# Forgetting attention in a two-block kernel: order of copies, splits and bank releases, and the forget row as two rounded rows

**Profiler page.** The page is one execution under the profiler, slowest core; times in us unless marked ns, Lnnn a source line. Parts: engine busy times, 40 slices in busy tenths (PEclk is TensorE's granted clock), DMA queues, the critical chain, the costliest instruction groups (busy, mean ns, idle before and its releaser), DMA issues.

```text
span 2146.4 us, 27668 instructions
## 1 busy us (share of the span) xinstructions
PE 2103.7 (98%) x11290; PEld 1714.2 (80%) x11290; DVE 992.2 (46%) x1344; ACT 686.6 (32%) x962; POOL 407.4 (19%) x286
## 2 busy tenths in 40 slices
PE   9999999999999999999999999899999999999998
PEld 7876688888878998888888878787877788888886
DVE  5346758437254336526625343722433554332335
ACT  6356633132123332314222222524333233212221
POOL 2000017838901101001781000200000210000001
PEclk9999999999999999999999999999999999999999
DMA  6210025534522332222553222122121223322321
GB/s 219 79 60 21 21 89 166 187 122 156 164 86 81 95 93 79 84 103 86 172 177 106 97 83 96 60 89 79 57 63 41 77 79 99 104 87 95 98 98 59
DMA packets 138985, 209.46 MB, mean 98 GB/s; under 512 B 5306, under 2 KB 114040, under 8 KB 138872
## 3 DMA queue, kind: packets, MB, share of 16 engines
q1 hardware_dynamic: 129904, 180.89, 26.0%
q0 software_dynamic: 6912, 25.17, 3.6%
q10 hardware_dynamic: 2056, 1.76, 0.3%
HBM read 205.70 MB, written 2.10 MB: 97 GB/s over the span
## 4 chain that ended last, share of the span: by engine, by line
PE 91%; DVE 4%; ACT 3%; POOL 1%; issue 1%; POOLq 0%; ACTq 0%; DVEq 0%
PE ps L1920 26%; PE ps L1922 26%; PE ps L1921 26%; PE ps L2301 1%; PE ps L2290 1%; PE ps L1962 1%; PE ps L2313 1%; PE ps L1954 1%; POOL rstd L591 1%; PE ps L2421 1%; PE ps L1955 1%; PE ps L2515 1%; PE ps L2492 1%; PE ps L2493 1%; DVE x_lo L1325 1%
## 5 line engine op out<-in xcount | busy, mean ns | idle before, releaser
L1281 DVE TENSOR_TENSOR w_lo<-w_raw,w_hi 128x2048 fp32r<-128x2048 f32 x161 | 373.7, 2321 | 587.6 <-ACT w_hi L697 587.6
L1920 PE MATMUL ps<-x_hi,w_hi 128*128 128x512 f32 x1248 | 502.6, 403 | 5.3 <-ACT v_ab L1166 3.9
L1922 PE MATMUL ps<-x_hi,w_lo 128*128 128x512 f32 x1248 | 493.3, 395 | 0.0
L1921 PE MATMUL ps<-x_lo,w_hi 128*128 128x512 f32 x1248 | 492.9, 395 | 0.0
L697 ACT ACTIVATE w_hi<-w_raw 128x2048 fp32r<-128x2048 f32 x162 | 309.7, 1912 | 523.5 <-PE ps L1922 414.5
L1920 PEld LDWEIGHTS ps<-x_hi,w_hi 128*128 128x128 f32 x1248 | 236.3, 189 | 71.4 <-issue 14.4
L1922 PEld LDWEIGHTS ps<-x_hi,w_lo 128*128 128x128 f32 x1248 | 235.3, 189 | 55.6
L1921 PEld LDWEIGHTS ps<-x_lo,w_hi 128*128 128x128 f32 x1248 | 235.7, 189 | 51.7 <-issue 0.5
L1920 PE MATMUL ps<-w_hi,h_hi 128*128 128x512 f32 x688 | 272.6, 396 | 1.3 <-DVE col_bias L1643 1.3
L1921 PE MATMUL ps<-w_lo,h_hi 128*128 128x512 f32 x688 | 272.1, 396 | 0.0
L1922 PE MATMUL ps<-w_hi,h_lo 128*128 128x512 f32 x688 | 272.1, 395 | 0.0
(11 more groups left out here) (348 smaller groups left out, 2708.3 us busy)
## 6 DMA issues: line engine op xcount, KB each, us to landing
w_raw<-in_ffn_w SPq DMA_DIRECT2D x64, 1024.0 KB, 5.4
ada_w<-in_w_ada POOLq DMA_DIRECT2D x48, 512.0 KB, 4.1
w_raw<-in_w_ffn_in SPq DMA_DIRECT2D x22, 1024.0 KB, 5.1
w_raw<-in_w_in SPq DMA_DIRECT2D x20, 1024.0 KB, 5.2
w_raw<-in_o_w_in SPq DMA_DIRECT2D x16, 1024.0 KB, 5.7
w_raw<-in_w_ffn_out SPq DMA_DIRECT2D x11, 1024.0 KB, 4.8
w_raw<-in_e_w_in SPq DMA_DIRECT2D x9, 1024.0 KB, 5.2
w_raw<-in_o_w_out SPq DMA_DIRECT2D x8, 1024.0 KB, 4.9
```

The lines of the kernel that those rows point to most:

```text
L1281: nc.vector.tensor_tensor(w_lo[:, slot, :], w_raw[:, slot, :], w_hi[:, slot, :].bitcast(F32), ALU.subtract).then_inc(w_lo_ready, 1)
L1920: nc.tensor.matmul(dst, a_hi, b_hi, start=start, stop=False)
L1921: nc.tensor.matmul(dst, a_hi, b_lo, start=False, stop=False)
L1922: return nc.tensor.matmul(dst, a_lo, b_hi, start=False, stop=stop_)
```

**Starting point.**

- median of 3 runs: 2147.79 us (2147.04 to 2149.18)
- profiled execution, its own time: 2148.23 us
- its span in the profile: 2146.4 us
- PE (TensorE) busy: 2103.7 us, 98%
- DVE (VectorE) busy: 992.2 us, 46%
- ACT (ScalarE) busy: 686.6 us, 32%
- entry of the attention, 1467.5 to 1483.5 us: PE busy 12.13 of 16.00 us, granted clock 0.79
- forgetting units, 1577.6 to 1675.0 us: PE busy 97.40 of 97.40 us, granted clock 1.00
- its end, 1697.8 to 1713.3 us: PE busy 13.11 of 15.50 us, granted clock 0.89

**Reference program.**

```python
def token_mixer(h, w_in, b_forget, w_up_a, w_up_b, w_out):
    z = h @ w_in
    qa, ka, va, qb, kb, vb, fz, gza, gzb = jnp.split(z, SPLIT_POINTS, axis=-1)
    ya = dilated_mixture(qa, ka, va) @ w_up_a
    yb = forgetting_attention(qb, kb, vb, fz, b_forget) @ w_up_b
    merged = jax.nn.sigmoid(gza) * ya + jax.nn.sigmoid(gzb) * yb
    return merged @ w_out

def forgetting_attention(qb, kb, vb, f_logit, b_forget):   # 4 heads of 64
    ...
    log_f = jax.nn.log_sigmoid(f_logit + b_forget)
    F = jnp.cumsum(log_f, axis=1).transpose(0, 2, 1)
    ...
        s = jnp.einsum('bqhd,bkhd->bhqk', qi, k).astype(jnp.float32) * scale
        s = s + (Fi[..., :, None] - F[..., None, :])
        s = jnp.where(kpos[None, :] <= qpos[:, None], s, -jnp.inf)
        p = jax.nn.softmax(s, axis=-1)
```

**Change tried.** ScalarE makes the last two far copies, then both exponentials, then the weight split. VectorE makes two maxima ahead of its split. TensorE's first filler steps wait for three far copies and the fourth is waited for behind them. At the end VectorE frees the banks ahead of its split, and makes the rests `mg_lo` of chunks 2 to 7 behind all gate products. The forget row is kept as a rounded row and its rounded rest, on partitions 0 to 3 and 32 to 35 of a tile that is zero elsewhere, and added by one fp32r matmul over 128 partitions.

```diff
+        f_pick = sb("f_pick", [P, 4], F32R)
...
+        f_two = place("f_two", [P, SEQ], W_ + 2, F32R)
...
+            take_far(2)
+            take_far(3)
+            exp_scores(0)
+            act.wait_ge(far_turned, 4)
+            exp_scores(1)
             n = S["s_small"].first + 1
             split_hi(n, n % 2, loaded(n), S["s_va"].done + 6)
-            take_far(2)
-            exp_scores(0)
-            take_far(3)
-            act.wait_ge(far_turned, 4)
-            exp_scores(1)
...
-            n = S["s_small"].first + 1
-            split_lo(n, n % 2)
...
-                nc.vector.tensor_tensor_scan(fa, ones[0:4, 0:1].broadcast_to([4, SEQ]), fb, 0.0,
-                                             ALU.mult, ALU.add).then_inc(f_made, 1)
+                chain.link(nc.vector.tensor_tensor_scan(fa, ones[0:4, 0:1].broadcast_to([4, SEQ]), fb, 0.0,
+                                                        ALU.mult, ALU.add))
+                nc.vector.tensor_tensor(f_pick[:, :], ident[:, 0:4], ident[:, 32:36], ALU.add)
+                chain.link(nc.vector.tensor_scalar(f_two[:, :], causal_row[:, :], 0.0, None, ALU.mult))
+                chain.link(nc.vector.tensor_copy(f_two[0:4, :], fa))
+                nc.vector.tensor_tensor(f_two[32:36, :], fa, f_two[0:4, :].bitcast(F32), ALU.subtract).then_inc(f_made, 1)
...
             max_scores(0)
             max_scores(1)
+            n = S["s_small"].first + 1
+            split_lo(n, n % 2)
...
             take_up(N_S + 2)
-            split_filled(N_S + 2)
+            dve.wait_ge(upa_gated, DK)
             dve.wait_ge(bank_free, 4 + S["s_upa"].unit)
             dve.sem_inc(bank_free, DK)
+            split_filled(N_S + 2)
...
-                if f >= 2:
+                if f in (2, 3):
                     mg_part(f - 2)
-            mg_part(DK - 2)
-            mg_part(DK - 1)
+            for f in range(2, DK):
+                mg_part(f)
...
-                    nc.tensor.matmul(ps[:, s, 0:n], ident[0:4, hd:hd + 1].broadcast_to([4, P]), f_row[0:4, 0:n],
+                    nc.tensor.matmul(ps[:, s, 0:n], f_pick[:, hd:hd + 1].broadcast_to([P, P]), f_two[:, 0:n],
                                      start=False, stop=True).then_inc(a_scored, 1)
...
-            pe.wait_ge(far_ready, 4)
+            pe.wait_ge(far_ready, 3)
             for j, k in filler.during(0):
                 fill(j, k)
+            pe.wait_ge(far_ready, 4)
```

**Forecast.** TensorE, busy 98% of the span, was taken to set the time. Gains of 5.8 + 2.5 + 8.9 = 17.2 us, less 1 for new short waits, gave 2131.5 us, range 2128 to 2136.5.

**Effect.**

| | before | after |
|---|---|---|
| median of 6 runs, us | 2148.68 (2147.04 to 2150.26) | 2140.99 (2138.69 to 2143.05) |
| profiled execution, its own time, us | 2148.23 | 2141.86 |
| span, us | 2146.4 | 2139.5 |

What follows compares the result with a forecast made beforehand.

Steps and rivals of the forecast that it cites:

- The step that failed: Whole kernel: TensorE sets the time in all three places, busy 98% of the span, so only its waits and work count.
- The entry of the attention, 5.8 us forecast: At the entry, TensorE's 3.87 us wait and the slow matmuls behind it vanish: 3.9 + 1.9 = 5.8 us.
- The end of the attention, 2.5 us forecast: At the end, banks released earlier: 1.5 us of the 2.39 us wait, perhaps 1.4 more from the clock; counted 2.5.
- The forget row, 8.9 us forecast: In the sixteen forgetting units, one rounded pass replaces two slow ones: 11.2 us becomes 2.3, saving 8.9.
- The microsecond taken off for new short waits: On the summed gain of 17.2 us: 1 us subtracted for new short waits.
- The rival told as the strongest: Twelve filler tiles wait for late weight splits: 35 us lost against 17 gained, 2166 us; slower given 0.02.

**Why the prediction was wrong.**

**The cause of the measured outcome.** The change gained about 16 us on TensorE's path and lost about 8 of them again, because its new tile of 16 bytes a partition pushed nearly all activations 32 bytes further from the weights' buffers, and the matmuls that read those buffers followed one another more slowly: by 1.0 ns on average, by 1 to 2 ns in two long steady stretches. With the same code and that tile placed where it moves nothing the kernel took 2133.18 us against 2149.08 before, 15.9 us less; as it was written it took 2140.99 against 2148.68, 7.7 less. And the kernel before, with nothing but 32 unused bytes in that spot, was slower by 9.1 us.

**The step that failed** is the first one: that only TensorE's own waits and its own work in the three places count, with the other matmuls at the pace they had. The sum 5.8 + 2.5 + 8.9 = 17.2 had no term for where the tiles lie. The traces give it. In the last up-projection the distance from one matmul to the next was 232.4 ns before, 234.3 after, 232.4 again with the tile put elsewhere; in a down-projection (1197 to 1250 us) 232.4, 233.3 and 232.4; in another one, at 525 to 585 us, it did not change. Over the whole kernel, with the two traces compared matmul by matmul, some 8,700 distances from one matmul that reads a weights' buffer to the next can be compared outside waits and changes of the clock. The loss over them was 9.0 us with the change as written, 1.3 with the tile put elsewhere, and 8.8 with 32 unused bytes in the kernel before. It shows in no list of waits, since an engine that is busy at a slower pace is busy.

**The entry of the attention, 5.8 us forecast** for a wait of 3.87 us that would vanish with the slow stretch behind it. Right: both are gone, and the matmuls behind them moved by 5.8 us against those ahead. The weight split that was made later came in time. Afterwards the kernel has a stretch of half clock a little later, which it had not in that place before, behind a wait of 1 us for the first turned scores that both kernels have. The windows over it (length, PE busy, number of matmuls, granted clock, DMA share, GB/s), before and then after:

```profile
1489.00:1494.00 5.00, 5.00 (x51) 1.00 0.15 25
1768.00:1774.00 6.00, 5.27 (x46) 1.00 0.06 8
```

```profile
1489.00:1494.00 5.00, 5.00 (x28) 0.66 0.25 64
1768.00:1774.00 6.00, 5.31 (x26) 0.72 0.01 3
```

It cost 1.5 us, and one at 1770 us 0.9 more. With the tile put elsewhere the first did not come, the second came at another time; what moves such a stretch was not found. The Trainium skill, "TensorE: Matmul & The Clock Gate", part 1, has the throttled clock as the default from which activity releases the engine; the traces agree as far as slow matmuls stand behind the wait of 3.87 us (granted clock 0.79 over the entry before, 1.00 after).

**The end of the attention, 2.5 us forecast** for an earlier release of the banks: 1.5 of a wait, and about 1 of the 1.4 that the clock might give. 2.9 measured: the wait fell from 2.39 to 0.96 us, which gives 1.4, and the clock stayed up, which gives the other 1.5. The wait's part is right. That the clock stayed up because the wait was shorter is not shown: in the kernel before with the forget row alone changed, the wait was still 2.40 us and the matmuls behind it ran at full pace all the same, and so they did with 64 unused bytes put into the kernel before. That part of the forecast may have come true by luck.

**The forget row, 8.9 us forecast** for one rounded pass in place of two of fp32. Right: 8.4 us in the kernel after, at its slower pace, and 8.7 with the tile put elsewhere. Alone, with nothing moved, it made the kernel faster by 11.3 us (interval 6.9 to 13.1), of which 8.7 lie in the forgetting units and 1.5 in a stretch of half clock that fell away.

**The microsecond taken off for new short waits** stood for something that did not come: apart from the shortened one at the end, the kernel after has no wait in this part that the kernel before had not. With the tile put elsewhere the time is 2133.2 us, inside the range of 2128 to 2136.5, since about as much went to a drift of 0.7 us ahead of the entry and to a stretch of half clock elsewhere. That the two agree is luck.

**The rival told as the strongest,** weight splits that come too late for the filler matmuls and cost 35 us, did not happen: no filler matmul waits for a split in the list of waits.

**Which reads meet.** That the distance between the weights' buffers with their neighbours and the activations is what counts is shown: all tiles moved together by 32 bytes took 2149.28 us against 2148.78 before, only the activations moved by 32 took 9.1 us more, moved by 64 took 9.1 us less. DMA transfers and the other engines can be told apart in the traces. In the two up-projections behind the attention, the distances during which no DMA packet was under way and neither VectorE, ScalarE nor GpSimd ran were 232.5 ns before (93 of them) and 234.2 after (102); with engines or DMA at work they were 232.4 and 234.3. So the loss needs no other engine and no transfer. What is left is what TensorE does itself: a matmul and the weight load that overlaps it read one tile from each side, so these two reads are the likely pair. That is argued and not shown. The 2,200 distances between matmuls that read no weights' buffer did not change (0.02 us together), but nearly all of those matmuls are plain fp32, so they do not settle it either.

**What to carry to other kernels.**

Place a new small tile where it moves no other, or before judging a change run the old kernel with the same spare bytes in the same spot; in a kernel with TensorE busy 98% of the time that alone was worth from +9 to -9 us of 2149, as much as the forget row, the largest step of this change. When two traces differ, pair the matmuls ahead of the change first: a creep there is neither the change's logic nor noise until it is shown. The best version seen here was the change with its tile widened to 64 bytes: 2122.3 us.

**What the runs showed of the hardware.**

The pace of a steady run of 128x512 fp32r matmuls at full granted clock depends on the distance in SBUF between the weights' buffers and the activations. Last up-projection: 232.4 ns as before, 234.3 with the activations 32 bytes further, 233.3 with 64 bytes. Down-projection (1197 to 1250 us): 232.4, 233.3 and 228.9 ns. Within one placement a stretch can also sit at 232.4 in one kernel and 233.3 in another, and that was not explained.

The Trainium skill, "SBUF — State Buffer", section "SBUF: two separate sides", says that of the engines' accesses only those at the shared pair of VectorE and GpSimd contend, and that TensorE never waits on anyone; the table in its part "A bandwidth-pool intuition that's wrong (but worth ruling out)" gives TensorE a second, independent read port for weights. Here TensorE's pace changed by up to 3.5 ns of 232 when only distances between tiles changed. That it did so with the other engines and DMA idle too agrees with the first of these. If it is two reads of TensorE's own that meet, they are not wholly independent; whichever it is, the measurement decides, and placement is not free.
